# Two-layer mixture-of-experts and memory kernel: the sort moved ahead of TensorE's branch, key features spread around the routing, the selection made in halves, the memory turned next to the tokens

## Chip, core and metric

The kernel runs on one core of one Trainium2 chip. The time is device microseconds of one launch; the kernel before takes 1751.75 us in the median of three runs (1750.61 to 1752.11). The core has TensorE (PE in the rows, its weight load PEld), VectorE (DVE), ScalarE (ACT), GpSimd (POOL) and SyncE (SP), which issues nearly all loads. A name with a q (SPq, DVEq, PEldq) is an engine's sequencer. They meet only at semaphores.

## What is computed

256 tokens of width 1024 in float32. The part around the change is one layer of routed experts, twice in the program:

```python
gp = softmax(ht @ rg_w + rg_b)                    # 4 groups
g_idx, g_prob = argmax(gp), max(gp)
el = (ht @ re_w + re_b).reshape(T, 4, 8)[g_idx]   # 8 experts in the chosen group
top_p, top_i = top_k(softmax(el), 2)
gates = g_prob * top_p / sum(top_p)
order = argsort(expert_ids, stable=True)          # rows sorted by expert
y = (silu(x @ w_gate[e]) * (x @ w_up[e])) @ w_down[e]     # 32 experts, 1024 -> 512 -> 1024
out[token] += y * gate
```

Ahead of layer 0 stands a pooling mixer; between the layers stands a latent attention; after layer 1 a second block (a state-space and mLSTM mixer, cross attention to a memory of 256 rows, a gated feed-forward). The cross attention needs keys and values of the memory: `norm(mem) @ x_wkv`. Its keys (8 features of 128) don't depend on the tokens, so the program works them out in pieces wherever TensorE has time: features 0 to 2 in the routing of layer 0, 3 and 4 in the attention, 5 to 7 in the routing of layer 1.

## The kernel before

Each engine has its own hand-written program. Weights come through a ring of six slabs of 2 MB (`slab`, `place_free`, L549): SyncE issues the load of a slab only when `slabs_done` says that TensorE is done with the slab that held its place. One more slab of each layer, the gate weights of the third expert, is loaded ahead into the arena. In layer 0 the first place is held by the memory's key weights (XK0), freed at the end of the third key feature; the next five by the first slabs of the experts. SyncE has, between the first slabs and the refill, small loads of its own: the router weights of layer 1 (L531 to L534) and two tensors of the state-space mixer (L547).

A layer of experts (`moe`) goes as follows on TensorE (L755 to L945). Filler matmuls (`keep_busy`, one 128x128 by 128 each, two instructions in the profile) bridge waits. X is turned (16 transposes, `turn`, L690), in layer 0 the memory too; ScalarE and VectorE evict the turned features with the norm's gain (L1411, L1761). Then come the logits (L772), in layer 0 a few transposes of vectors (L779, L783), the first key feature (`mem_keys`, L706, eight matmuls of 128x256, each two records of 128x256 in the profile), the counting and ranking matmuls (L792 to L796), and the second key feature. VectorE meanwhile works out group, experts and one-hots (L1801 to L1830), then from the counts each row's position (L1845 to L1854) and the selection matrices: for each of 512 sorted positions and each token a 0 or 1 (`sel`, L1857 and L1860), then diagonals for spreading the gates (L1866), and slots.

Whether an expert has more than 64 rows is known only here, so there are two versions of the experts' code, `long` and `short`. Every engine loads the largest count into a register and branches (PE L934 and L936, ACT L1524 and L1526, DVE L1955 and L1957), with a prefetch hint further up (PE L790, DVE L1843). With this input the short one runs. Inside it TensorE sorts the first 256 rows (`sort(0)`: eight features by two matmuls with `sel`, L803), works out the third key feature (L706) and then the first expert's gate and up (L858). VectorE and ScalarE evict half of the sorted features each (`sorted_out`, L1884 and L1471); VectorE loads two starts (L1900) and copies the first two windows of sorted rows (L1910), which the first expert waits for. The second half of the sort follows beside the first two experts. From there on each expert is gate and up (L858), the turned hidden (L874), the combination of the last expert (L887) and down (L901).

The semaphore `norm_xn` counts normed halves in the order pool, ffn0, mem, ...; the turn of the memory waits for the count of ffn0 and mem. `select_ready` goes up once after the whole selection and once after the diagonals. `xkv_mm`, `xkv_out` order key features against ScalarE's copies out of PSUM (`park_keys`, L1430, and L1515) and their stores (L1434). `slabs_done` is raised at the end of the third feature.

## Time and profile before

| | |
|---|---|
| median of three runs | 1751.75 us (1750.61 to 1752.11) |
| profiled execution | 1746.86 us, span 1745.1 us |
| TensorE | 1629.0 us busy (93%), granted clock 0.99 of full |
| VectorE, ScalarE, GpSimd | 451.1, 232.3, 97.7 us busy |
| loaded | 504 MB from HBM, mean 291 GB/s, in the experts' stretches 426 GB/s |
| layer 0, from the turn of X to the first expert | 30 to 69 us |
| layer 1, the same | 674 to 704 us |

Times in the rows are from the start of the span. In a timeline a row is: start, duration, engine, line, operation, output and inputs, count, and in brackets how long the engine had been idle and what ended it. A row of the chain of waits is start, duration, what. The granted clock (PEclk) is a share of 2.4 GHz: 1.00 or 0.50. A busy TensorE is not one at its peak, as its matmuls overlap and their ends are modelled.

### The profile page before, as it was taken

The numbers are of one execution on the slowest core, as the hardware profiler recorded it, in microseconds if no ns is written. First come the engines' busy times: TensorE is split into PE (matmuls) and PEld (weight loads), VectorE is DVE, ScalarE is ACT, GpSimd is POOL, SyncE is SP. The second block draws the span as 40 slices with busy tenths as digits, with TensorE's granted clock in tenths as the row PEclk, the third lists the DMA queues.
The fourth block names the chain that finished last, engine by engine and source line by source line (L and its number), as shares of the span: only waits on it lengthen the run. The fifth ranks groups of instructions, "written<-read, shape, count | busy, mean of one in ns | idle before, by whom it ended". The sixth has DMA issues, their size and how long they took to land.

```text
span 1745.1 us, 22336 instructions
## 1 busy us (share of the span) xinstructions
PE 1629.0 (93%) x9165; PEld 1013.5 (58%) x9165; DVE 451.1 (26%) x959; ACT 232.3 (13%) x503; POOL 97.7 (6%) x165
## 2 busy tenths in 40 slices
PE   7899999898989999999988888889999998999998
PEld 6654544444446756755444444448577777688843
DVE  4311111111113324131111111124976111244411
ACT  4110100000002121100000000022123012100000
POOL 2300000000000000193000000010000000000000
PEclk9999999999999999999999999999999999999999
DMA  9899999999998442799999999996243441354400
GB/s 335 295 368 426 427 426 426 426 427 426 426 420 290 175 169 97 303 416 426 426 425 426 427 426 426 426 377 227 91 145 118 172 144 50 129 163 154 145 24 24
DMA packets 106756, 508.23 MB, mean 291 GB/s; under 512 B 16874, under 2 KB 46155, under 8 KB 73675
## 3 DMA queue, kind: packets, MB, share of 16 engines
...
HBM read 504.28 MB, written 3.15 MB: 291 GB/s over the span
## 4 chain that ended last, share of the span: by engine, by line
PE 58%; DMA 33%; DVE 6%; ACT 1%; issue 1%; POOL 0%; SPq 0%; DVEq 0%; ACTq 0%; POOLq 0%
DMA ring<-in_w_up 32%; PE PS L858 13%; PE PS L1343 9%; PE PS L1108 4%; PE PS L1353 4%; PE PS L901 4%; PE PS L1119 2%; PE PS L887 2%; PE PS L803 2%; PE PS L1282 2%; PE PS L1292 2%; PE PS L1271 2%; PE PS L1091 2%; PE PS L721 2%; PE PS L706 1%
## 5 line engine op out<-in xcount | busy, mean ns | idle before, releaser
L858 PE MATMUL PS<-ring,arena 128*64 128x256 f32 x4032 | 457.7, 381 | 61.5 <-DMA ring<-in_w_up 50.3
L858 PEld LDWEIGHTS PS<-ring,arena 128*64 128x64 f32 x4032 | 287.9, 137 | 252.1 <-DMA ring<-in_w_up 69.4
L901 PE MATMUL PS<-ring,arena 128*64 128x512 f32 x1024 | 233.8, 598 | 1.2 <-ACT arena L1491 1.2
L1917 DVE TENSOR_TENSOR arena<-PS,arena 128x256 f32<-128x256 f32 x64 | 27.2, 424 | 736.0 <-ACT arena L1483 736.0
L901 PEld LDWEIGHTS PS<-ring,arena 128*64 128x64 f32 x1024 | 68.2, 136 | 157.9 <-issue 157.9
L1343 PE MATMUL PS<-hT,ring 128*128 128x256 f32 x704 | 152.2, 379 | 0.6 <-issue 0.6
L1343 PEld LDWEIGHTS PS<-hT,ring 128*128 128x128 f32 x704 | 133.7, 190 | 18.9 <-issue 0.8
L887 PE MATMUL PS<-arena,hT 64*128 64x512 f32 x512 | 127.2, 615 | 1.9 <-ACT arena L1500 1.9
L1108 PE MATMUL PS<-hT,ring 128*128 128x256 f32 x448 | 100.5, 386 | 1.3 <-issue 1.3
L1108 PEld LDWEIGHTS PS<-hT,ring 128*128 128x128 f32 x448 | 86.2, 194 | 14.7 <-issue 2.9
L1491 ACT ACTIVATE arena<-PS 128x256 f32<-128x256 f32 x64 | 24.6, 384 | 517.7 <-PE PS L874 517.7
L1500 ACT ACTIVATE arena<-PS 128x512 f32<-128x512 f32 x64 | 38.2, 597 | 306.2 <-PE PS L901 306.2
L1353 PE MATMUL PS<-ring,arena 128*128 128x512 f32 x176 | 75.7, 592 | 0.0
L887 PEld LDWEIGHTS PS<-arena,hT 64*128 64x128 f32 x512 | 44.1, 186 | 41.5 <-issue 30.2
L1353 PEld LDWEIGHTS PS<-ring,arena 128*128 128x128 f32 x176 | 33.4, 190 | 41.7 <-issue 41.4
L1929 DVE SCALAR_TENSOR_TENSOR hT<-hT,arena 128x512 f32<-128x512 f32 x64 | 51.4, 803 | 0.2
L2094 DVE TENSOR_SCALAR arena<-PS,VT 128x256 f32<-128x256 f32 x52 | 24.8, 537 | 93.3 <-PE PS L1343 93.2
L2099 DVE SCALAR_TENSOR_TENSOR arena<-PS,VT,arena 128x255 f32<-128x255 f32 (+2 forms) x112 | 46.8, 475 | 1.2
L1400 ACT ACTIVATE XN<-X 128x1024 f32<-128x1024 f32 x18 | 18.9, 1050 | 175.5 <-DVE X L2273 72.7
L803 PE MATMUL PS<-arena,XN 128*128 128x256 f32 x128 | 34.6, 430 | 6.9 <-issue 6.9
L803 PEld LDWEIGHTS PS<-arena,XN 128*128 128x128 f32 x128 | 32.5, 335 | 10.2 <-issue 8.9
L728 PE MATMUL PS<-const 128*128 128x128 f32 x230 | 30.2, 286 | 6.6 <-DMA const<-in_const 6.6
...
## 6 DMA issues: line engine op xcount, KB each, us to landing
...
```

The source lines that it names most:

```text
L721: mm = pe.matmul(PS[:, 1, :], hT[:, k, t * P:(t + 1) * P], w[:, k, :], start=(k == 0), stop=(k == KD - 1))
L803: mm = pe.matmul(PS[:, 4 * half + c // 2, c % 2 * T:(c % 2 + 1) * T], XN_rows[:, t, c, :], sel[:, t, half * T:(half + 1) * T], start=(t == ...
L858: mm = pe.matmul(PS[half * WINDOW:(half + 1) * WINDOW, bank, m * half_f:(m + 1) * half_f], xw[bank][:, k, :], mat[:, k, half * half_f:(hal ...
L887: mm = pe.matmul(PS[:, 4 + 2 * t + half, :], buf[rows, t * P:(t + 1) * P], y2[rows, :], start=first, stop=last, skip_group_check=True)
L901: mm = pe.matmul(PS[half * WINDOW:(half + 1) * WINDOW, 3, :], hidT[:, w, k * WINDOW:(k + 1) * WINDOW], mat[:, k, half * 512:(half + 1) * 5 ...
L1091: mm = pe.matmul(PS[:, 2 + 2 * half + t, :], oT[:, h, t * P:(t + 1) * P], w[:, h, :], start=(h == 0), stop=(h == HEADS - 1))
L1108: mm = pe.matmul(PS[:, b, f % 2 * T:(f % 2 + 1) * T], w[:, k, f * P:(f + 1) * P], x[:, k, :], start=(k == 0), stop=(k == kx - 1))
L1343: mm = pe.matmul(PS[:, 2 * (j % 2) + h, f * T:(f + 1) * T], w[:, k, h, f * P:(f + 1) * P], hT[:, k, :], start=(k == 0), stop=(k == KD - 1))
L1353: mm = pe.matmul(PS[:, 4 + 2 * t + half, :], gF[:, c, t * P:(t + 1) * P], w[:, c - 4 * j, half * 512:(half + 1) * 512], start=(c == 0), st ...
L1500: act.activation(y2, PS[:, 3, :], ACT.Copy).then_inc(g["y_sbuf"], 1)
L1929: dve.scalar_tensor_tensor(gates2, slots[:, 0, :], slot_of[:, w, bass.ds(linear(e, 1, 0), 1)], slots[:, 1, :], ALU.is_equal, ALU.mult).the ...
L2099: ins = dve.scalar_tensor_tensor(v, ps(f)[:, 0:T - back], taps[f][back], v, ALU.mult, ALU.add)
```

## The change

On TensorE, layer 0: 13 filler matmuls for 7 ahead of the turn of X; the turn of the memory waits for two halves less (its norm is counted ahead of ffn0's); the transposes of vectors no longer wait for the memory's evictions and go to PSUM banks 5 and 6; seven of the eight matmuls of key feature 0 stand ahead of the ranking, the eighth and six of feature 1 behind it. Layer 1: half of key feature 5 ahead of the turn of X and half behind it, both in place of filler; feature 6 ahead of the ranking, seven matmuls of feature 7 behind it. In both: the wait for the selection, the hint, the first half of the sort and the rest of the keys stand ahead of the register load and the branch, and no longer in the branch's two bodies. VectorE makes the selection in two halves of 256 positions and raises `select_ready` after the first. ScalarE parks keys after its evictions of the sort in layer 0; in layer 1 feature 5 after its evictions of X, the other two in one copy later.

```diff
--- before.py
+++ after.py
@@ -273,7 +273,7 @@
 
 NORMS = ("pool", "mem", "ffn0", "attn", "ffn1", "first_out", "mix", "cross", "ffn", "out")
 TURNED = ("pool", "ffn0", "mem", "attn", "ffn1", "mix", "cross", "ffn")
-SCALED = tuple(name for name in TURNED if name != "attn")
+SCALED = ("pool", "mem", "ffn0", "ffn1", "mix", "cross", "ffn")
 
 SEMAPHORES = (
 
@@ -696,13 +696,13 @@
                 pe.wait_ge(s["norm_hT_act"], m + 1)
 
 
-            def mem_keys(n, x, fs, bank, col):
+            def mem_keys(n, x, fs, bank, col, ks=range(KD)):
 
                 slab_wait(n)
                 wide = 256 if n == MLA0 + 2 else 384
                 w = slab(n)[:, 0:KD * wide].rearrange("p (k n) -> p k n", k=KD)
                 for i, f in enumerate(fs):
-                    for k in range(KD):
+                    for k in ks:
                         mm = pe.matmul(PS[:, bank, col + i * T:col + (i + 1) * T], w[:, k, f * P:(f + 1) * P], x[:, k, :],
                                        start=(k == 0), stop=(k == KD - 1), skip_group_check=True)
                 return mm
@@ -754,15 +754,20 @@
 
             def moe(layer, name, n0):
                 q = layer
-
-                keep_busy(7, (7, 4)[layer])
+                keys = (XK0, MLA0 + 10)[layer]
+
+                if layer == 0:
+                    keep_busy(7, 13)
+                else:
+                    pe.wait_ge(s["hm_moved"], 2)
+                    mem_keys(keys, hmT, (0,), 0, 0, range(KD // 2))
                 pe.wait_ge(s["x_ready"], MOE_X[layer])
                 turn(X)
                 if layer == 0:
                     pe.wait_ge(s["norm_xn"], TT * (SCALED.index("mem") + 1))
                     turn(memt, 0)
                 else:
-                    keep_busy(3, 6)
+                    mem_keys(keys, hmT, (0,), 0, 0, range(KD // 2, KD)).then_inc(s["xkv_mm"], 1)
                 hT_wait(name)
 
                 pe.wait_ge(s["row_loaded"], 64 * (q + 1))
@@ -773,28 +778,28 @@
                 mm.then_inc(s["logits"], 1)
                 if layer == 0:
                     pe.wait_ge(s["vec2_loaded"], 16 * (len(VEC_PARTS) - FIRST_VECTORS))
-                    hT_wait("mem")
                     for v in range(VEC_TILES):
                         r = min(P, VEC_N - v * P)
-                        mm = pe.transpose(PS[:, 2, v * P:v * P + r], vec_rows[0:r, v, :], ident[0:r, 0:r])
+                        mm = pe.transpose(PS[:, 5, v * P:v * P + r], vec_rows[0:r, v, :], ident[0:r, 0:r])
                     mm.then_inc(s["vec_turned"], 1)
                     pe.wait_ge(s["s5_loaded"], 16 * 3)
                     pe.wait_ge(s["s5_small"], 1)
-                    pe.transpose(PS[:, 3, 0:3 * S5J], s5_rows[0:3 * S5J, :], ident[0:3 * S5J, 0:3 * S5J]).then_inc(s["s5_turned"], 1)
-
+                    pe.transpose(PS[:, 6, 0:3 * S5J], s5_rows[0:3 * S5J, :], ident[0:3 * S5J, 0:3 * S5J]).then_inc(s["s5_turned"], 1)
+
+                ahead = KD - 1 if layer == 0 else KD
                 if layer == 0:
-                    mem_keys(XK0, hmT, (0,), 7, 0)
-                else:
-                    pe.wait_ge(s["hm_moved"], 2)
-                    mem_keys(MLA0 + 10, hmT, (0,), 7, 0)
-                hint = pe.mark_branch_hint_location()
+                    hT_wait("mem")
+                mem_keys(keys, hmT, (layer,), 7, 0, range(ahead))
                 pe.wait_ge(s["route_onehot"], q + 1)
                 pe.matmul(PS[:, 1, 0:EXPERTS], cc("tri_strict"), both[:, 0, :], start=True, stop=True)
                 pe.matmul(PS[:, 1, EXPERTS:2 * EXPERTS], cc("tri_strict"), both[:, 1, :], start=True, stop=False)
                 pe.matmul(PS[:, 1, EXPERTS:2 * EXPERTS], ones, both[:, 0, :], start=False, stop=True)
                 pe.matmul(PS[:, 1, 64:64 + EXPERTS], ones, both[:, 0, :], start=True, stop=False)
                 pe.matmul(PS[:, 1, 64:64 + EXPERTS], ones, both[:, 1, :], start=False, stop=True).then_inc(s["route_rank"], 1)
-                mem_keys((XK0, MLA0 + 10)[layer], hmT, (1,), 7, T).then_inc(s["xkv_mm"], 1)
+                if layer == 0:
+                    mem_keys(keys, hmT, (0,), 7, 0, range(ahead, KD))
+                beside_select = ahead - 1
+                mem_keys(keys, hmT, (layer + 1,), 7, T, range(beside_select))
 
                 def sort(half, pairs=range(KD // 2)):
 
@@ -918,10 +923,6 @@
                                 combine(before(e), windows - 1, windows == 1 and is_first(before(e)))
                             down(e, w, last)
 
-                    pe.wait_ge(s["select_ready"], 2 * q + 1)
-                    pe.wait_ge(s["s5_dt"], 1)
-                    sort(0)
-                    mem_keys((XK0, MLA0 + 10)[layer], hmT, (2,), 6, 0).then_inc(s["slabs_done"], 1)
                     sorted_wait(0)
                     for w in range(windows):
                         gate_up((0, 0), w)
@@ -930,6 +931,17 @@
                     expert_steps(pe, step)
                     combine((EXPERTS // BODY - 1, BODY - 1), windows - 1, last=True)
 
+                pe.wait_ge(s["select_ready"], 2 * q + 1)
+                pe.wait_ge(s["s5_dt"], 1)
+                if layer:
+                    pe.wait_ge(s["xkv_out"], 9)
+                hint = pe.mark_branch_hint_location()
+                sort(0)
+                if layer == 0:
+                    mem_keys(keys, hmT, (1,), 7, T, range(beside_select, KD)).then_inc(s["xkv_mm"], 1)
+                    mem_keys(keys, hmT, (2,), 6, 0).then_inc(s["slabs_done"], 1)
+                else:
+                    mem_keys(keys, hmT, (2,), 7, T, range(beside_select, KD)).then_inc(s["slabs_done"], 1)
                 pe.wait_ge(s["route_done"], q + 1)
                 most = pe.value_load(starts[0:1, EXPERTS:EXPERTS + 1], min_val=0, max_val=T)
                 short, long, after = (f"pe_{part}_{layer}" for part in ("short", "long", "after"))
@@ -1442,6 +1454,9 @@
                 if layer:
                     act.wait_ge(s["hm_moved"], 2)
                 hT_upper(name, ["ffn_norm"], KD * layer)
+                if layer:
+                    act.wait_ge(s["xkv_mm"], 5)
+                    park_keys(5, 1, 0)
                 if layer == 0:
                     hT_upper("mem", ["mem_norm_g_2"], dsts=[hmT], bank=0)
 
@@ -1452,15 +1467,13 @@
                 act.activation(r0[:, 2:4], r0[:, 0:2], ACT.Exp).then_inc(s["route_e2"], 1)
                 if layer == 0:
                     act.wait_ge(s["s5_turned"], 1)
-                    act.activation(lre, PS[:, 3, 0:S5J], ACT.Copy)
-                    act.activation(lim, PS[:, 3, S5J:2 * S5J], ACT.Copy)
-                    act.activation(dt, PS[:, 3, 2 * S5J:3 * S5J], ACT.Exp).then_inc(s["s5_dt"], 1)
+                    act.activation(lre, PS[:, 6, 0:S5J], ACT.Copy)
+                    act.activation(lim, PS[:, 6, S5J:2 * S5J], ACT.Copy)
+                    act.activation(dt, PS[:, 6, 2 * S5J:3 * S5J], ACT.Exp).then_inc(s["s5_dt"], 1)
                     act.wait_ge(s["s5_th"], 1)
                     act.activation(rad, xdt, ACT.Exp)
                     act.activation(sh, th, ACT.Sin, scale=0.5)
                     act.activation(s1, th, ACT.Sin).then_inc(s["s5_sin"], 1)
-                act.wait_ge(s["xkv_mm"], (1, 5)[layer])
-                park_keys((0, 5)[layer], 2, 7)
                 act.wait_ge(s["fgain_loaded"], 16)
                 if layer:
                     act.wait_ge(s["xkv_stored1"], 16 * 2)
@@ -1510,10 +1523,16 @@
                             copy_y(e, w, last)
 
                     sorted_out(0)
-                    act.wait_ge(s["slabs_done"], n0)
-                    f = (0, 5)[layer]
-                    act.activation(xk_out[f][:, 2, :], PS[:, 6, 0:T], ACT.Copy).then_inc(s["xkv_out"], 1)
-                    store_keys(f, 3, (2, 10)[layer])
+                    if layer == 0:
+                        act.wait_ge(s["xkv_mm"], 1)
+                        park_keys(0, 2, 7)
+                        act.wait_ge(s["slabs_done"], n0)
+                        act.activation(xk_out[0][:, 2, :], PS[:, 6, 0:T], ACT.Copy).then_inc(s["xkv_out"], 1)
+                        store_keys(0, 3, 2)
+                    else:
+                        act.wait_ge(s["slabs_done"], n0)
+                        act.activation(xk_out[5][:, 1:3, :].rearrange("p f n -> p (f n)"), PS[:, 7, :], ACT.Copy).then_inc(s["xkv_out"], 1)
+                        store_keys(5, 3, 10)
                     for w in range(windows):
                         if w:
                             copy_hid((0, 0), w - 1)
@@ -1830,7 +1849,7 @@
                 dve.tensor_tensor(both, oh[:, 0], oh[:, 1], ALU.add).then_inc(s["route_onehot"], 1)
                 if layer == 0:
                     dve.wait_ge(s["vec_turned"], 2)
-                    dve.tensor_copy(VT[:, FIRST_ROWS:VEC_N], PS[:, 2, FIRST_ROWS:VEC_N]).then_inc(s["vec_ready"], 1)
+                    dve.tensor_copy(VT[:, FIRST_ROWS:VEC_N], PS[:, 5, FIRST_ROWS:VEC_N]).then_inc(s["vec_ready"], 1)
 
                 dve.wait_ge(s["route_exp"], q + 1)
                 step(dve.tensor_reduce(r0[:, 4:6], gex, AX.X, ALU.add))
@@ -1853,12 +1872,16 @@
                 step(dve.tensor_tensor(own, oh, base[:, None, :, :].to_broadcast([P, TOP_K, TT, EXPERTS]), ALU.mult))
                 step(dve.tensor_reduce(pos[:, :, :, 0], own, AX.X, ALU.add))
 
-                for t in range(TT):
-                    last = dve.tensor_scalar(selb[:, t, :], cc("iota"), pos[:, 1, t, :], None, ALU.is_equal)
-                step(last)
-                for t in range(TT):
-                    last = dve.scalar_tensor_tensor(sel[:, t, :], cc("iota"), pos[:, 0, t, :], selb[:, t, :], ALU.is_equal, ALU.add)
-                last.then_inc(s["select_ready"], 1)
+                for half in range(2):
+                    cols = slice(half * T, (half + 1) * T)
+                    for t in range(TT):
+                        last = dve.tensor_scalar(selb[:, t, cols], cc("iota")[:, cols], pos[:, 1, t, :], None, ALU.is_equal)
+                    step(last)
+                    for t in range(TT):
+                        last = dve.scalar_tensor_tensor(sel[:, t, cols], cc("iota")[:, cols], pos[:, 0, t, :], selb[:, t, cols],
+                                                        ALU.is_equal, ALU.add)
+                    if half == 0:
+                        last.then_inc(s["select_ready"], 1)
 
                 for i, v in enumerate((pos, gat)):
                     for k in range(TOP_K):
```

## Rows read from the trace of the kernel before

**Rows 1.** The chain that ended last, shares of the span by line
```profile
DMA ring<-in_w_up 32%; PE PS L858 13%; PE PS L1343 9%; PE PS L1108 4%; PE PS L1353 4%; PE PS L901 4%; PE PS L1119 2%; PE PS L887 2%; PE PS L803 2%; PE PS L1282 2%; PE PS L1292 2%; PE PS L1271 2%; PE PS L1091 2%; PE PS L721 2%; PE PS L706 1%
```
**Rows 2.** The same chain in order of time: start us, us, what
```profile
194.49 23.54 DMA ring<-in_w_up
...
487.45 25.76 DMA ring<-in_w_up
...
829.37 23.65 DMA ring<-in_w_up
```
**Rows 3.** Busy by stretch: us, PE, PEld, DVE, ACT, POOL, PEclk, DMA, GB/s
```profile
120.00:194.00 74.00, 74.00 (x528) 38.76 (x526) 10.71 (x22) 6.87 (x16) 0.00 (x0) 1.00 1.01 426
```
**Rows 4.** Timeline, SyncE's queue, layer 0
```profile
60.01 2.66 SPq L547 DMA_DIRECT2D arena<-in_s_b_im  x1
69.22 0.34 SPq L574 DMA_DIRECT2D ring<-in_w_up  x1
```
**Rows 5.** Timeline, TensorE, layer 1
```profile
687.00 3.70 PE L706 MATMUL PS<-arena,ring 128*128 128x256 f32 x16
692.61 7.99 PE L803 MATMUL PS<-arena,XN 128*128 128x256 f32 x32 [1.91 <-issue]
...
703.99 7.13 PE L858 MATMUL PS<-ring,arena 128*64 128x256 f32 x64
```
**Rows 6.** Timeline, TensorE, layer 0
```profile
30.05 3.57 PE L690 MATMUL PS<-const,X 128*128 128x128 f32 x16 [2.24 <-DVE X L1783]
34.61 1.97 PE L690 MATMUL PS<-const,arena 128*128 128x128 f32 x16 [0.98 <-DVE XN L1752]
36.41 3.66 PE L772 MATMUL PS<-arena,hT 128*128 128x36 f32 x32
...
40.50 5.37 PE L706 MATMUL PS<-arena,ring 128*128 128x256 f32 x16
45.70 0.30 PE L792 MATMUL PS<-arena,const 128*128 128x32 f32 x2
...
55.44 10.29 PE L803 MATMUL PS<-arena,XN 128*128 128x256 f32 x32 [5.01 <-issue]
```
**Rows 7.** Busy by stretch, the same columns, at and ahead of half clock
```profile
30.20:33.60 3.40, 3.40 (x16) 3.02 (x15) 2.39 (x6) 2.11 (x5) 1.67 (x1) 0.50 1.02 434
...
54.10:60.90 6.80, 5.46 (x13) 4.45 (x14) 0.56 (x3) 0.00 (x0) 5.02 (x26) 0.50 0.71 198
...
1170.90:1173.60 2.70, 0.00 (x0) 0.00 (x0) 2.60 (x5) 2.27 (x7) 2.60 (x3) 1.00 1.05 398
1173.70:1177.10 3.40, 3.35 (x15) 2.94 (x16) 1.64 (x4) 2.31 (x7) 0.51 (x1) 0.50 1.05 388
```
**Rows 8.** Timeline, VectorE, layer 0
```profile
44.18 0.23 DVE L1830 TENSOR_TENSOR arena<-arena 128x64 f32<-128x64 f32 x1
...
46.94 0.19 DVE L1845 COPY arena<-PS 128x32 f32<-128x32 f32 x1 [1.30 <-PE PS L796]
...
48.79 0.88 DVE L1857 TENSOR_SCALAR arena<-const,arena 128x512 f32<-128x512 f32 x2
49.70 1.41 DVE L1860 SCALAR_TENSOR_TENSOR arena<-const,arena 128x512 f32<-128x512 f32 x2
51.03 1.65 DVE L1866 TENSOR_SCALAR arena<-const,arena 128x128 f32<-128x128 f32 x8
...
61.96 1.66 DVE L1884 TENSOR_SCALAR arena<-PS,ffn_gain 128x256 f32<-128x256 f32 x4 [7.23 <-PE PS L803]
```
**Rows 9.** Timeline, VectorE, layer 1
```profile
699.50 1.66 DVE L1884 TENSOR_SCALAR arena<-PS,ffn_gain 128x256 f32<-128x256 f32 x4 [4.80 <-PE PS L803]
701.71 0.76 DVE L1910 COPY arena<-arena 128x512 f32 x2 [0.55 <-ACT arena L1471]
```
**Rows 10.** Lines 936 and 1900, sequencers: duration ns min/median/max, first and last start
```profile
L936 PEldq COMPARE_BRANCH  x2: 3492/4950/6407, 48.9 to 689.0; - x2
...
L1900 DVEq TENSOR_LOAD <-starts x64: 300/303/321, 60.7 to 1138.5; - x64
```

## The prediction

> **What bounds the kernel now.** I read first the chain of work that ended last, as shares of the span: a third of it is the loading of expert weights [rows 1]. That does not say where a microsecond is lost, so the second view is the same chain in order of time. In each of the two mixture layers TensorE leads from its first expert on, and only from 194.49 us (layer 0) and 829.37 us (layer 1) does the chain wait for weights; in layer 0 a piece of 23.54 us and then ten of 25.8 us, the last at 487.45 [rows 2]. The third view is the busy share of the DMA engines by stretch: 1.01 from 120 us on [rows 3]. So the DMA stream runs without a hole from about the fourth expert on, and what it began late it never makes good. It cannot begin earlier because its slots are full: SyncE issues the next slab only at 69.22 us, when TensorE has given the first slot back, and its own small loads keep it until 62.67 us [rows 4]. The number that counts is therefore the time at which the first expert's gate and up matmuls start: 69.1 us in layer 0, just ahead of SyncE's issue [rows 4], and 703.99 us in layer 1 [rows 5]. A microsecond there is a microsecond of the kernel, in each layer; this is what I look for in every part.
>
> **Layer 0, part by part.** (1) Memory turned at once. Before, the filler ends early and TensorE idles 2.24 us, so the 16 transposes of X take 3.57 us at half clock (granted 0.50, 1.2 GHz); the same 16 of the memory take 1.97 us, and wait for the norm of X (0.98 us) [rows 6, 7]. With six more filler matmuls (12 records) and the lower semaphore count the idle stretch goes and both turns run back to back at 0.123 us a transpose: 30.05 + 1.97 + 1.97 = 33.99 us, so the logits start at 34.0 and not 36.41: -2.4 us. The evictions of X follow the faster turn and lie under the memory's. (2) Keys around the routing. The first feature's eight matmuls (16 records) ran from 40.50 for 5.37 us, which kept the rank matmuls until 45.70, though VectorE's one-hots were there at 44.41 [rows 6, 8]. Now seven go ahead: start 38.1, 14 records at 0.216 us (3.70 us for 16 with the last one's drain, [rows 5]) end at 41.1, or at 42.8 if the clock is as low as before (5.37/16 each). The one-hots come at 42.0. I take 42.5 for the rank, -3.2 us. VectorE copies the counts at 43.8 in place of 46.94, -3.1 us. The transposes of vectors, moved ahead of the wait for the memory's evictions and to other banks, cost nothing: those evictions end under the logits. (3) Selection in halves. From the copy of the counts to the end of the selection are 51.11 - 46.94 = 4.17 us [rows 8]. An instruction of 512 columns starts 0.40 us after the last and one of 128 columns 0.20 us (8 in 1.65 us) [rows 8], so some 0.13 us of each is fixed; at 256 columns 0.27 us, and 0.40 us for the two-input one (now 0.67). The first half is ready 0.8 us sooner, and all that VectorE does behind the second half comes 0.65 us later, because four more instructions pay the fixed part, with one more wait between them. Select ready: 43.8 + 3.35 = 47.2 us; the 14 key records beside it end at 46.7. The Trainium skill, page "VectorE: DVE Perf Modes", section "The TRN2 errata", speaks against such a cut: SBUF operands pay a fixed time per instruction, and it advises tiles of 512 elements or more. By the rows above that fixed part is a third of the instruction, not all of it; were it all, the sum would be 1.7 us worse in each layer, which is a rival below. (4) Sort ahead of the branch. Before, TensorE stood 5.01 us at its branch and then sorted at half clock for 10.29 us [rows 6, 7]. Now the sort starts at 47.2 and takes the 8.0 us of [rows 5]: 55.2; two key matmuls and then eight more (20 records, 4.3 us) end at 59.5. The first slot is free then, SyncE at 62.67; the slabs behind it need slots that only the first expert frees, so that does not bind.
>
> (5) What is late next: VectorE's branch. Before, VectorE had done its work at 61.96 - 7.23 = 54.73 us and did its first eviction of the sort at 61.96, though the first quarter of the sort was there at about 55.44 + 10.29/4 = 58.0; in layer 1 it stood 4.80 us in the same place [rows 8, 9]. It loads a register, branches, waits for the code of the short path and loads two more: the first of these at 60.7 us, so they take 1.26 us and all three some 2.0, and the rest, 5.2 and 2.8 us, is the wait for code [rows 10]. The hint that stands well ahead of the branch did not spare it, so moving TensorE's hint costs and gains nothing. TensorE's own two branches took 6.41 and 3.49 us [rows 10]: long where slabs are landing, short where the DMA engines are idle. VectorE now arrives at 54.73 - 3.1 + 0.65 = 52.3 us, deeper in the slab traffic. The new stall is not in the trace: from below 4.80 us, from above until the old 61.96 us (9.7 us). I take 7.7 us, near the 7.23 us of the same layer: 60.0 us. Four evictions (1.66 us) and the first window copy, begun 0.15 us later and 0.38 us long [rows 8, 9], let the first expert start at 62.3 us: **-6.8 us**; with the bounds -8.5 (then TensorE's keys and branch set it) to -4.9.
> TensorE's branch sits now between the keys and the first expert. In layer 1 it began at 689.0 with 1.7 us of key matmuls still queued in the array (they end at 690.70) [rows 5, 10], so I let it begin at 57.8 us here, when most slab traffic is over; 3.5 us give 61.3, under VectorE's 62.3.
>
> **Layer 1.** The keys of the first feature replace filler on both sides of the turn; its first 8 records take 1.7 us at 0.216, the eight filler records 1.0 at 0.123, and half a microsecond of that was idle, so the turn starts some 0.1 us later. ACT's new wait for them, with its parking copy, stands ahead of its table load and the exponentials, which wait for VectorE's maxima, several us later, anyway. The one-hots and the rank stay where they were: 687.0 us. Seven key matmuls end at 690.0, the first half is ready at 690.6, and the sort starts there and not at 692.61: 2.0 us sooner, done at 698.5; one key matmul (0.43 us) follows where eight stood: 699.0. The wait for ACT's copy of bank 0 is long met. But VectorE is 0.65 us later than before: evictions at 699.50 + 0.65 = 700.15, end 701.8, window at 702.0 and ready 702.4, first expert 702.5 against 703.99 [rows 5, 9]: -1.5, with the 0.1 above **-1.4 us**. Most of the gain on TensorE is lost to VectorE's branch. ACT's parking copies, moved behind its evictions of the sort, cost nothing under the gate and up matmuls of the first expert; uncovered it would be one copy.
>
> **The clock.** TensorE would now idle from 59.5 to 62.3 and from 699.0 to 702.5 us ahead of the first expert. A stretch without matmuls of 2.24 us ended in half clock, likewise one of 2.7 us at 1170.9, and the one of 5.01 us was followed by 6.8 us of it; the 1.91 us of layer 1 were not, as the sort of 8.0 us behind them shows against 10.29 [rows 5, 6, 7]. The cost of one fall is 3.57 - 1.97 = 1.6 us [rows 6]. I take one in each layer: **+3.2 us**.
>
> **Sum:** -6.8 - 1.4 + 3.2 = -5.0 us. The profiled execution took 1746.86 us (span 1745.1), which gives 1741.9; it lies 4.9 us under the median of the three runs, so on the median 1751.75 - 5.0 = **1746.7 us**. A measurement of this kernel can tell some 0.2% (3.5 us) from no change.
>
> **Rivals.**
> - The clock holds after one or both idle stretches: -6.6 or -8.2, 1745.1 or 1743.5 us. For it: 1.91 us was harmless; against: every longer one was not. Chance 0.22.
> - The clock stays low twice as long after one or both, as after 50.43 us [rows 7], or TensorE's branch meets the slab traffic (57.8 + 6.4 = 64.2): -3.4 to -1.8, up to 1750.0 us. Chance 0.17.
> - Half-width instructions cost as much as whole ones: no 0.8 us for the sort and 2.3 us, not 0.65, ahead of VectorE's branch; 1.7 us in each layer, -1.7, 1750.1 us. Against it the 0.20 us start to start at 128 columns. Chance 0.04.
> - Slower: VectorE's longer code moves the short path, so that its evictions and the window copies fall into two blocks of code and a second fetch follows the first ahead of the first expert. Price: another such stall, 2.8 us in layer 1 and 5.2 in layer 0 [rows 10]: -5.0 + 8.0 = +3.0, 1754.8 us. It decides from 5 us on. For it: the stalls are the fetch's, by their length in traffic; against: after its branch VectorE ran from its first eviction to the window copies with only a wait for ACT between. The Trainium skill, page "Runtime: NRT & Kernel Launch", section "Instruction fetch mechanics", says that a taken branch outside the held blocks stalls for a fetch; no row shows where the blocks end. Chance 0.05.
> - It does nothing: the weights' stream is not held by the first slots. Against: [rows 3, 4]. 1751.7 us. Chance 0.04.
> The forecast has 0.48. Range: 1743.0, near the undisturbed clock, to 1750.8, which takes in the double low stretches; outside lie the slower rival and the tail of none. Over 0.2% faster: most of the forecast (0.38), the clock that holds, a little of the third: 0.64. Within 0.2%: 0.30. Slower by more: 0.06.
>
> **What would show it.** In layer 0 logits at 34.0, rank near 42.5, sort near 47.2 and about 8 us long, VectorE's first eviction near 60, first expert near 62.3 with a half clock behind it; in layer 1 sort near 690.6 on the old time axis (less what layer 0 gained) and the first expert 1.4 us sooner. The first wait for weights in each layer should move by as much. Wrong if VectorE's stall does not grow with its earlier arrival, if the expert start is set by TensorE's branch, or if the experts' start moves and the wait for weights does not.

## The result and the profile after

The changed kernel takes 1743.16 us in the median of 20 runs (1738.88 to 1750.68), the kernel before 1748.47 us in the same comparison: a ratio of 0.9968, with a 95% interval from 0.9955 to 0.9981, so between 3.3 and 7.9 us faster. The three runs that stood ahead of the prediction (median 1751.75 us) lay 3.3 us above the median of twenty. The profiled execution took 1745.04 us, span 1743.2: only 1.8 us under the profiled one of the kernel before, so the two traces by themselves show less than the medians do.

The two programs start their turns at slightly different times, so I measure each layer from its first transpose of X. The first expert starts 31.61 us behind it in layer 0, where [rows 6] and a first expert at 69.12 gave 39.06; in layer 1 it starts 30.90 us behind it, where it had been 30.02. **The whole gain lies in layer 0.** TensorE's timeline there, to be laid beside [rows 6]:

```profile
start us, us, engine line op out<-in xcount [idle before <-releaser]
29.25 1.97 PE L690 MATMUL PS<-const,X 128*128 128x128 f32 x16 [0.17 <-DVE X L1802]
31.05 1.91 PE L690 MATMUL PS<-const,arena 128*128 128x128 f32 x16
32.80 3.66 PE L777 MATMUL PS<-arena,hT 128*128 128x36 f32 x32
...
36.89 3.29 PE L706 MATMUL PS<-arena,ring 128*128 128x256 f32 x14
40.85 0.41 PE L794 MATMUL PS<-arena,const 128*128 128x32 f32 x2 [0.68 <-DVE arena L1849]
...
45.71 8.01 PE L808 MATMUL PS<-arena,XN 128*128 128x256 f32 x32 [0.46 <-DVE arena L1881]
53.56 4.48 PE L706 MATMUL PS<-arena,ring 128*128 128x256 f32 x20
60.86 8.81 PE L863 MATMUL PS<-ring,arena 128*64 128x256 f32 x64 [2.82 <-DVE arena L1933]
```

Both turns run back to back at full clock, the logits start 3.55 us behind the first transpose (6.36 before), and TensorE idles only 0.46 us ahead of a sort that takes 8.01 us; then come 2.82 us in which TensorE waits for VectorE's window copy (L1933). The first expert's block took 8.81 us where it had taken 7.13 in layer 1 of before [rows 5]. VectorE, to be laid beside [rows 8]:

```profile
42.19 0.19 DVE L1864 COPY arena<-PS 128x32 f32<-128x32 f32 x1 [0.17 <-PE PS L798]
...
44.03 0.62 DVE L1878 TENSOR_SCALAR arena<-const,arena 128x256 f32<-128x256 f32 x2
44.69 0.88 DVE L1881 SCALAR_TENSOR_TENSOR arena<-const,arena 128x256 f32<-128x256 f32 x2
...
58.33 1.66 DVE L1907 TENSOR_SCALAR arena<-PS,ffn_gain 128x256 f32<-128x256 f32 x4 [7.70 <-issue]
60.18 0.78 DVE L1933 COPY arena<-arena 128x512 f32 x2 [0.19 <-issue]
```

VectorE stands 7.70 us between its last work and its first eviction, though the first quarter of the sort is there at 47.7 us. Its sequencer's rows say where it stands (duration in ns, min, median and max, then first and last start; layer 0 is the first):

```profile
L1980 DVEq COMPARE_BRANCH  x2: 86/88/90, 51.4 to 693.4; - x2
...
L1923 DVEq TENSOR_LOAD <-starts x64: 300/304/326, 57.0 to 1136.0; - x64
```

In layer 0 the branch is issued at 51.4 us and the next instruction with a record, a register load, starts at 57.0. Three packets of the instruction queue q14 run in between and none of q8; that fits a wait for VectorE's code, though the view doesn't say whose queue it is. VectorE's branch sets the first expert now. In layer 1 the same two engines, beside [rows 5, 9]:

```profile
672.82 4.30 PE L777 MATMUL PS<-arena,hT 128*128 128x36 f32 x32
676.92 6.51 PE L706 MATMUL PS<-arena,ring 128*128 128x256 f32 x16
...
688.02 8.01 PE L808 MATMUL PS<-arena,XN 128*128 128x256 f32 x32 [0.44 <-DVE arena L1881]
...
700.13 8.58 PE L863 MATMUL PS<-ring,arena 128*64 128x256 f32 x64 [3.67 <-DVE arena L1933]
```
```profile
697.60 1.66 DVE L1907 TENSOR_SCALAR arena<-PS,ffn_gain 128x256 f32<-128x256 f32 x4 [4.95 <-issue]
```

Here too VectorE stands 4.95 us, and TensorE idles 3.67 us for it. Two blocks are slow, the key matmuls behind the logits and the first expert; the granted clock says why. The table of stretches, columns as in [rows 3]:

```profile
61.40:64.80 3.40, 3.40 (x20) 2.38 (x18) 0.00 (x0) 0.00 (x0) 0.11 (x1) 0.50 0.78 81
675.80:682.60 6.80, 6.80 (x20) 5.65 (x20) 4.64 (x32) 0.41 (x2) 0.00 (x0) 0.50 0.00 0
699.70:703.10 3.40, 2.97 (x14) 1.90 (x16) 0.52 (x2) 0.00 (x0) 0.00 (x0) 0.50 0.94 361
```

In this execution half clock follows each idle stretch ahead of a first expert (2.82 and 3.67 us), and it also came at 675.8 with no idle stretch at all. One row was expected to look like [rows 10], that of TensorE's two branches:

```profile
L948 PEldq COMPARE_BRANCH  x2: 399/428/457, 54.9 to 692.7; - x2
```

They took 0.40 and 0.46 us in place of 6.41 and 3.49.

The prediction said that the waits for weights would move as the first experts do. The first wait for weights in layer 1 comes 2.4 us sooner than in [rows 2], which is the first expert's 3.9 us on this axis less the 1.5 that its block is longer:

```profile
826.96 23.66 DMA ring<-in_w_up
```

In layer 0 the chain that ended last doesn't reach back to the weights in this trace, so I take TensorE's own last wait for them, before and after:

```profile
513.26 3.67 PE L858 MATMUL PS<-ring,arena 128*64 128x256 f32 x32 [1.13 <-DMA ring<-in_w_up]
...
508.34 3.67 PE L863 MATMUL PS<-ring,arena 128*64 128x256 f32 x32 [1.13 <-DMA ring<-in_w_up]
```

That is 4.9 us sooner, where the first expert's block ended 6.6 us sooner (76.25 and 69.67 us). In run 1 it was 5.3 for 5.4, in run 3 9.7 for 9.5. In nine of the traces, this one among them, the first wait for weights in layer 0 came at 196 to 202 us and not at 208 to 221, and in these 1.1 to 2.5 us of the earlier start were lost on the way. The reason is open.

### The profile page after: what moved, and what is told of

It is laid out like the page before. It is cut to its first block, busy times and chain, and to the rows that moved or that the text cites. A ratio compares the mean times of both kernels' runs of the same rounds, so it can differ in the third digit from the quotient of the medians.

```text
span 1743.2 us, 22328 instructions
## 1 busy us (share of the span) xinstructions
PE 1630.2 (94%) x9157; PEld 1014.8 (58%) x9157; DVE 451.9 (26%) x967; ACT 232.0 (13%) x503; POOL 97.5 (6%) x165
## 4 chain that ended last, share of the span: by engine, by line
PE 39%; DMA 16%; DVE 3%; ACT 1%; issue 1%; DVEq 0%; ACTq 0%
DMA ring<-in_w_up 16%; PE PS L1355 9%; PE PS L863 6%; PE PS L1120 5%; PE PS L1365 4%; PE PS L1131 2%; PE PS L906 2%; PE PS L1294 2%; PE PS L1304 2%; PE PS L1283 2%; PE PS L892 1%; ACT XN L1412 1%; PE PS L808 0%; DVE arena L2122 0%; PE PS L1332 0%
## 5 line engine op out<-in xcount | busy, mean ns | idle before, releaser
L1952 DVE SCALAR_TENSOR_TENSOR hT<-hT,arena 128x512 f32<-128x512 f32 x64 | 51.4, 803 | 0.2
L1933 DVE COPY arena<-arena 128x512 f32 x64 | 28.2, 443 | 26.5 <-issue 23.0
L879 PEld LDWEIGHTS PS<-const,arena 128*128 128x128 f32 x128 | 20.3, 206 | 24.8 <-issue 24.7
```

The source lines that it names most:

```text
L1952: dve.scalar_tensor_tensor(gates2, slots[:, 0, :], slot_of[:, w, bass.ds(linear(e, 1, 0), 1)], slots[:, 1, :], ALU.is_equal, ALU.mult).the ...
```

## The experiments

Eighteen runs. Runs 1 and 9 are the kernels after and before themselves, 11 and 17 repeat 8 and 3, and the others are one of the two kernels with a small edit. "Moved by 12" means that an engine's later code lies 12 instructions further on, because idle-time instructions were added ahead of it. The table gives the times from a layer's first transpose to the start of its first expert (A) and, in brackets, the length of that expert's first block, which is 7.13 us at full clock; each is one profiled execution. The ratio is to the kernel before, with its interval.

| kernel | A, layer 0 | A, layer 1 | ratio |
|---|---|---|---|
| before | 39.06 (7.13) | 30.02 (7.13) | 1 |
| before, second profile (run 9) | 38.78 (7.13) | 29.45 (7.13) | |
| after | 31.61 (8.81) | 30.90 (8.58) | 0.9968 [0.9955, 0.9981] |
| 1 after again | 31.81 (8.81) | 29.39 (9.68) | 0.9970 [0.9956, 0.9984] |
| 2 selection whole | 30.82 (7.13) | 28.47 (7.13) | 0.9957 [0.9940, 0.9974] |
| 3 VectorE's branch first | 29.51 (7.13) | 26.38 (7.13) | 0.9905 [0.9884, 0.9925] |
| 4 filler ahead of expert | 31.93 (7.13) | 29.11 (7.13) | 0.9941 [0.9919, 0.9963] |
| 5 VectorE's hint late | 31.50 (7.13) | 29.27 (9.97) | 0.9972 [0.9957, 0.9987] |
| 6 TensorE's hint at its old place | 31.94 (8.81) | 29.30 (9.67) | 0.9956 [0.9943, 0.9969] |
| 7 sort alone | 35.16 (7.13) | 29.44 (7.13) | 0.9970 [0.9958, 0.9982] |
| 8 start alone | 32.07 (8.72) | 31.10 (7.13) | 0.9946 [0.9926, 0.9966] |
| 10 code moved by 12 | 34.93 (7.13) | 29.44 (7.13) | 0.9959 [0.9946, 0.9971] |
| 11 start alone again | 31.32 (7.13) | 29.43 (7.13) | 0.9961 [0.9947, 0.9976] |
| 12 start, code not moved | 35.93 (7.13) | 29.44 (7.13) | 0.9976 [0.9963, 0.9988] |
| 13 as 10, no TensorE hint | 42.04 (7.13) | 29.83 (7.13) | 0.9991 [0.9976, 1.0007] |
| 14 after, code moved by 12 | 31.98 (8.81) | 29.20 (9.85) | 0.9949 [0.9932, 0.9967] |
| 15 after, VectorE code moved by 12 | 31.70 (7.13) | 28.75 (7.13) | 0.9966 [0.9949, 0.9982] |
| 16 the same by 48 | 32.65 (10.11) | 28.97 (9.93) | 0.9955 [0.9932, 0.9977] |
| 17 as 3, again | 29.53 (7.13) | 26.38 (7.13) | 0.9912 [0.9893, 0.9931] |
| 18 before with 10 and 3 | 37.03 (7.13) | 29.44 (7.13) | 0.9963 [0.9950, 0.9976] |

**Is VectorE's branch what sets the first expert, and what do the halves cost?** Run 1 is the kernel after unchanged.

> The changed kernel itself, beside the variants of the same call. Theory (the end is set by when the first expert starts in each layer, and that by VectorE's branch): layer 0's first expert 31.6 us after the start of the turn of X as in its first trace, layer 1's 29.0 us after it if the clock stays full around the logits, 30.9 us if it falls there; TensorE idle 2.8 and 3.7 us ahead of them. Rival (the clock's falls around the logits of layer 1 come with the change): half clock at layer 1's logits again. Time 0.995 to 0.998 of the kernel before.

Layer 0 came out as the first time (31.81 us). In layer 1 the logits ran at full clock and the keys behind them at half for a shorter time, 5.39 us for 6.51, and the first expert came at 29.39 us, between the two cases named. Its block took 9.68 us, 1.1 more than in the first trace. Run 2 makes the selection whole again:

```diff
-for half in range(2):
-    cols = slice(half * T, (half + 1) * T)
...
+for t in range(TT):
+    last = dve.tensor_scalar(selb[:, t, :], cc("iota"), pos[:, 1, t, :], None, ALU.is_equal)
```

> The changed kernel with the selection made whole again, everything else kept. Theory (VectorE's branch is the bound): TensorE's sort starts 0.8 us later, but VectorE reaches its branch 0.6 us sooner, so the first expert of layer 1 starts 0.6 us SOONER than in the changed kernel, counted from VectorE's copy of the counts; in layer 0 0 to 0.6 us, as the wait for code grows where it comes earlier. Rival (the sort's start still counts): the first experts 0.8 us later. Total within 1.5 us of the changed kernel either way.

From VectorE's copy of the counts to the first expert it took 17.94 and 14.86 us where the kernel after took 18.67 and 15.62 (18.93 and 15.77 in run 1): 0.7 to 1.0 us less, although its sort starts 0.8 us later behind the counts. The halves bring the sort forward and the branch back, and the branch counts. This rests on the traces; the ratios do not resolve it.

Run 3 moves VectorE's eight diagonals and its slot arithmetic, 1.65 and some 2 us, behind its branch, evictions and window copies:

```diff
-for i, v in enumerate((pos, gat)):
-    for k in range(TOP_K):
...
+def spread_and_slots():
...
 window(*second, start_1)
+spread_and_slots()
```

> The changed kernel with VectorE's diagonals and slots (3.4 us) moved behind its branch, its evictions of the sort and its first two window copies. Theory: VectorE's wait for code then lies under the sort; layer 1's first expert starts about 697.0 instead of 700.13 on the axis of the changed trace (3 us sooner), layer 0's 1.5 to 2.8 us sooner (TensorE's keys end at 58.0), TensorE's idle stretch shrinks to about 1 us and the half clock at the first expert of layer 1 goes (another 1.6 us): 5 to 9 us less than the changed kernel in all. Rival (TensorE's own branch or ScalarE is close behind): first experts less than 1 us sooner. Rival (the weights' stream is bound elsewhere): first experts sooner, total unchanged.

```profile
55.59 1.66 DVE L1909 TENSOR_SCALAR arena<-PS,ffn_gain 128x256 f32<-128x256 f32 x4 [6.95 <-PE PS L808]
...
686.62 1.66 DVE L1909 TENSOR_SCALAR arena<-PS,ffn_gain 128x256 f32<-128x256 f32 x4 [4.26 <-issue]
```
```profile
55.19 4.48 PE L706 MATMUL PS<-arena,ring 128*128 128x256 f32 x20
59.60 7.13 PE L863 MATMUL PS<-ring,arena 128*64 128x256 f32 x64
...
690.86 7.13 PE L863 MATMUL PS<-ring,arena 128*64 128x256 f32 x64 [1.36 <-DVE arena L1935]
```

From VectorE's branch to its next register load it takes 5.6 and 3.1 us, as long as ever, but that now lies beside the sort. The first expert starts 2.1 and some 3 us sooner, with no idle stretch in layer 0, 1.36 us in layer 1 and full clock in both. In layer 1 the window copy now waits 1.90 us for ScalarE's evictions (L1484), which come next. Of all kernels this is the shortest: 1733.68 us beside 1745.08 for the kernel after in the same comparison, a ratio of 0.9905, and 0.9912 the second time (run 17). This version beats both kernels.

> The kernel after with VectorE's diagonals and slots behind its branch, evictions and windows, once more, against the 0.9905 of six runs. Theory: VectorE reaches its branch 3.5 us sooner, the wait for its code (5.6 and 3.1 us) lies beside the sort, first experts 29.5 and 26.4 us behind the turn, no half clock ahead of them, ratio 0.9895 to 0.992. Rival (the first runs were lucky): 0.993 or more.

**What does the clock cost?** Run 4 adds 12 (layer 0) and 15 (layer 1) filler matmuls where TensorE idled ahead of the first expert.

```diff
+keep_busy(5, (12, 15)[layer])
 sorted_wait(0)
```

> The changed kernel with 12 (layer 0) and 15 (layer 1) filler matmuls ahead of TensorE's wait for the sorted windows, 2.9 and 3.7 us at full clock. Theory of the clock: no half clock at the first experts, whose 64 gate and up records take 7.1 us and not 8.6 to 8.8; starts unmoved; 3 us less than the changed kernel. Rival (the falls are from elsewhere): the first experts stay at 8.6 us or more.

```profile
61.39 7.13 PE L863 MATMUL PS<-ring,arena 128*64 128x256 f32 x64 [0.46 <-DVE arena L1934]
...
698.13 7.13 PE L863 MATMUL PS<-ring,arena 128*64 128x256 f32 x64 [0.18 <-issue]
```

The starts stay, the blocks are 7.13 us again. Against 8.81 and 8.58 that is 1.7 and 1.5 us, and up to 3.0 in related kernels (10.11 us in layer 0 of run 16). The median is 1741.14 us beside 1745.08 for the kernel after in the same comparison, though the two intervals overlap. The fall is not certain after such a gap: there was none after 2.60 us idle (run 5, layer 0), 2.41 (run 10, layer 0), or 2.96 and 3.73 (run 15, both layers), which is as long as in the kernel after.

**What made TensorE's branch short?** Runs 5 and 6 move the prefetch hints, VectorE's to just ahead of its diagonals, TensorE's back to where it was.

```diff
-hint = dve.mark_branch_hint_location()
 dve.wait_ge(s["route_rank"], q + 1)
...
+hint = dve.mark_branch_hint_location()
 for i, v in enumerate((pos, gat)):
```

> The kernel after, with VectorE's prefetch hint no longer ahead of its wait for the ranks but just ahead of the diagonals, 24 instructions before the branch; nothing else differs. Theory A (a hint works when it stands close ahead of the branch and the engine is not waiting behind it, as TensorE's now does): the branch to its first register load shrinks from 5.7 and 3.0 us to under 1 us in both layers, the first eviction then follows the first quarter of the sort, and the first expert starts 3 to 5 us sooner in layer 0 and 1 to 3 us in layer 1: ratio to before 0.992 to 0.995. Theory B (VectorE's code is fetched only at the branch wherever its hint stands): stall, first expert and time as in the kernel after, ratio 0.997. In between: the fetch starts at the later hint and part of it is covered, by the 4 us or so that the diagonals and slots take.

```diff
-hint = pe.mark_branch_hint_location()
 sort(0)
...
+hint = pe.mark_branch_hint_location()
 pe.wait_ge(s["route_onehot"], q + 1)
```

> The kernel after, with TensorE's prefetch hint back where the kernel before had it, ahead of its wait for the one-hots; the sort stays ahead of the branch. Theory A (the place of the hint decides: ahead of several waits it brings no fetch): TensorE's branch takes 3.5 to 6.5 us again, from about 55 us in layer 0 it ends near 60 to 61.5, and the first expert starts 0 to 1 us later than in the kernel after, layer 1 from 693.0 to 696.5, hidden. Theory B (the hint works now because 8 us of sort lie between hint and branch, or because the fetch finds less traffic): the branch takes 0.4 us here too. The time: within 0.1% of the kernel after by either, at most 1 us more by A.

Theory A, that the place of the hint decides, fell in both. VectorE's eviction still came after 7.50 and 4.91 us, and TensorE's branch took 0.40 and 0.45 us with its hint at the old place. Runs 7 and 8 then take one part of the change alone.

```diff
+pe.wait_ge(s["select_ready"], 2 * q + 1)
+pe.wait_ge(s["s5_dt"], 1)
+sort(0)
+mem_keys((XK0, MLA0 + 10)[layer], hmT, (2,), 6, 0).then_inc(s["slabs_done"], 1)
 pe.wait_ge(s["route_done"], q + 1)
```

> The kernel before with one part of the change: the sort and the third key feature stand ahead of TensorE's branch. Fillers, keys, selection and hints as before. Theory (each layer is set by the later of VectorE's branch and of sort plus keys): layer 0 sort at 51.3 for 8.0 us, eviction at 62, first expert at 64.3 (before 69.1), so -4.8 us; layer 1 sort 1.1 us sooner, but eight key matmuls behind it keep the array until about 703.1 on the old axis, -0.9 us; no half clock ahead of the first experts, since the idle is under 2 us: together -5.7 us, ratio 0.9967, as much as the whole change. Rival (the earlier selection was needed too, and the move alone only exchanges the branch's wait for the keys'): 0 to -2 us, ratio 0.999 to 1.0. It also tells whether the half clock around the logits of layer 1, which the kernel after shows and the one trace of before does not, comes with the keys in place of the filler: by that theory none here.

```diff
-SCALED = tuple(name for name in TURNED if name != "attn")
+SCALED = ("pool", "mem", "ffn0", "ffn1", "mix", "cross", "ffn")
...
-keep_busy(7, (7, 4)[layer])
+keep_busy(7, (13, 4)[layer])
```

> The kernel before with one part of the change: the memory is normalised and turned straight behind X in layer 0, with 13 filler matmuls in place of 7. Theory: no half clock at the turns, logits 2.4 us sooner, TensorE at its branch 2.4 us sooner; its stall there in the slab traffic is 6.4 us or somewhat more, and the sort stands behind it, so first expert -1.0 to -2.4 us, ratio 0.9987 to 0.9994. Rival (the stalls end when the traffic ends, whatever the arrival): 0, ratio 1.000.

The sort alone gave the ratio that was expected, with its branch at 0.40 us. In layer 0 it gave 3.9 us where 4.8 had been expected; in layer 1 0.6 us against the first profile of the kernel before and nothing against the second. The start alone was the surprise: at most 2.4 us had been expected, and it gave as much as the whole change, with 32.07 us in layer 0, because TensorE's branch there took 1.75 us. Neither the turn nor the filler has to do with the branch, except that six more filler matmuls move TensorE's later code by 12 instructions. The half clock around layer 1's logits came here too (4.46 us for the logits, 6.34 for the keys behind them), where layer 1's keys are as before. Runs 9 to 12 follow up the short branch.

> The kernel before itself, a second profiled execution of it. It tells what belongs to the program and what to one execution. Theory A (TensorE's two branch stalls of 6.41 and 3.49 us belong to the program, by where its code lies in the fetched blocks): 6 to 7 and 3.3 to 3.6 us again, first experts 39 us and 30 us behind the first turn of their layer. Theory B (they were that execution's): another length, under 2 us in at least one layer. The half clock around the logits of layer 1 may or may not come: if it does, it is no part of the change.

```profile
L936 PEldq COMPARE_BRANCH  x2: 462/3322/6183, 48.2 to 688.8; - x2
```
```profile
54.54 10.60 PE L803 MATMUL PS<-arena,XN 128*128 128x256 f32 x32 [4.84 <-issue]
...
691.32 8.03 PE L803 MATMUL PS<-arena,XN 128*128 128x256 f32 x32 [0.74 <-DVE arena L1860]
```
```profile
681.10:684.50 3.40, 3.40 (x9) 2.67 (x9) 3.05 (x24) 0.41 (x2) 0.00 (x0) 0.50 0.00 0
```

So in the kernel before the stall of layer 0 belongs to the program (6.18 and 6.41 us), that of layer 1 does not: 0.46 us here. Half clock in layer 1's keys also comes before the change.

> The kernel before with six more filler matmuls (12 instructions) in the idle stretch at TensorE's start (10.1 to 11.3 us), where they cost nothing: all of TensorE's code behind them lies 12 instructions further on, and nothing else differs. Theory A (the place of the branch in the fetched blocks of code decides whether its code is there): the branch takes under 2 us in layer 0 and 0.4 us in layer 1 as in the kernel with the layer-0 start alone, the sort starts with the selection, first expert -3 to -5 us in layer 0 and -1 us in layer 1, ratio 0.9965 to 0.998. Theory B (the place does not matter): stalls 6.4 and 3.5 us, ratio 1.000.

```diff
-keep_busy(7, 8)
+keep_busy(7, 14)
 pe.wait_ge(s["vec_loaded"], 16 * FIRST_VECTORS)
```
```profile
L936 PEldq COMPARE_BRANCH  x2: 358/1153/1948, 48.5 to 686.9; - x2
```
```profile
50.78 8.02 PE L803 MATMUL PS<-arena,XN 128*128 128x256 f32 x32 [0.78 <-DVE arena L1860]
58.63 3.62 PE L706 MATMUL PS<-arena,ring 128*128 128x256 f32 x16
64.66 7.13 PE L858 MATMUL PS<-ring,arena 128*64 128x256 f32 x64 [2.41 <-DVE arena L1910]
```

**Six filler matmuls in an idle stretch at the start of the program, and nothing of the change, gave 0.9959**, as much as the whole change. The branch took 1.95 us, less than the selection still needed, so the sort started with it, at full clock.

```profile
q8 instruction: 1, 0.02, 0.7%
...
q8 instruction: 1, 0.02, 1.5%
```

The first row is the kernel before from 44 to 53.5 us; from 44 to 52.7 there is none, so the packet starts some 4 us behind the start of the branch (48.9 us). The second is run 10 from 44 to 48.4 us, so there it starts ahead of the branch (48.5 us). In runs 8, 9, 11 and 12 too the branch ended 2 to 3 us behind the start of such a packet. The long branches of TensorE in layer 0 are waits for code.

> The layer-0 start alone (memory turned straight behind X, 13 fillers) once more, against the 0.9946 of its six runs. Theory: the 0.9946 is right in sign and a little lucky in size, 0.995 to 0.997, for its first experts start 7.0 and 3.4 us sooner behind the kernel's start than before, of which an added half clock takes some back. If 0.9946 holds, this one part gives as much as the whole change. Rival: it gives 0.998 to 0.999, the 2.4 us of the turn alone.

Run 12 adds to run 8's edit:

```diff
-keep_busy(7, 8)
+keep_busy(7, 5)
...
-keep_busy(7, 7)
+keep_busy(7, 4)
```

> The layer-0 start alone, but with the six added filler matmuls taken from the two earlier groups of fillers (8 to 5 and 7 to 4), so that all code behind the turn lies where it lay in the kernel before. Theory A (place of the code): the branch stalls 5 to 6.5 us from about 46 us in layer 0 and 3.5 us in layer 1, sort and first expert 2 to 4 us later in layer 0 and 1 us in layer 1 than with the start alone: ratio 0.997 to 0.999. Theory B (place does not matter, an earlier arrival or the execution does): stalls of 1.8 and 0.4 us, and the ratio of the start alone.

```profile
L936 PEldq COMPARE_BRANCH  x2: 462/3272/6082, 44.8 to 688.4; - x2
```
```profile
51.08 5.02 PE L803 MATMUL PS<-arena,XN 128*128 128x256 f32 x11 [4.69 <-issue]
57.10 5.40 PE L803 MATMUL PS<-arena,XN 128*128 128x256 f32 x21 [1.00 <-issue]
```

The start alone gave 0.9961 the second time. With its later code put back where it lay, the branch took 6.08 us again, the first part of the sort came at half clock, and 3.9 to 4.6 us of the start's gain in layer 0 were gone. The ratio was 0.9976; its interval overlaps that of 0.9961, so the finding rests on the traces, which agree from both sides. Run 13 leaves out TensorE's hint in the moved program, and run 14 moves the code of the kernel after.

```diff
-hint = pe.mark_branch_hint_location()
...
-pe.br_cond(most <= WINDOW, short, long).branch_hint(hint)
+pe.br_cond(most <= WINDOW, short, long)
```

> The kernel before with its code 12 instructions further on, as in the run that moved it, and TensorE's prefetch hint taken out. Theory A (the block with the branch's target is fetched by running on in sequence, and the hint is idle): the fetch record lies again shortly ahead of the branch in layer 0 (47.9 against 48.5 us there), the branch takes 2 to 3.5 us, in layer 1 0.4 us, ratio 0.996. Theory B (the hint brings the block, and the place of the code only decides whether it can): without it the fetch follows the branch by 1 us in layer 1 and by 4 us in layer 0, stalls 3.5 and 6.4 us, first experts 4 us and 0.6 us later, ratio 0.999 to 1.000.

```profile
L935 PEldq COMPARE_BRANCH  x2: 3304/4642/5981, 52.9 to 693.6; - x2
```

> The kernel after with the same six filler matmuls in TensorE's idle start: the place of its code moved by 12 instructions. Theory (in this kernel the sort lies ahead of the branch and covers the fetch wherever it comes; VectorE's branch is what is late): TensorE's branch 0.4 to 0.5 us in both layers, first experts 31.6 and 29.4 to 30.9 us behind the turn, ratio as the kernel after, 0.996 to 0.998. Rival (the place matters here too): a branch of 2.5 us or more in one layer, or another time by over 0.2%.

Without the hint the stalls of 5.98 and 3.30 us are back and the gain is gone, 0.9991. So the hint most likely does bring the code, and the place of the code decides whether it can. One thing keeps that from being shown outright: the hint is an instruction itself, so without it the branch of layer 0 lies one instruction further forward than in run 10, and this was not tried apart. In layer 1, with the code unmoved and the hint in place, the branch took 3.49 us in one trace and 0.46 in two (runs 9 and 12). The kernel after does not depend on where its code lies: 0.39 and 0.46 us when moved. Runs 15 and 16 put 12 and 48 small memsets at VectorE's idle start.

```diff
+for i in range(12):
+    dve.memset(diag[:, i // 32, i // 8 % 4, i % 8 * 16:i % 8 * 16 + 16], 0.0)
 dve.wait_ge(s["x_loaded"], 16)
```

> The kernel after with twelve small memsets at VectorE's start, where it idles for 11 us: VectorE's code lies 12 instructions further on. Theory A (the place decides for VectorE as for TensorE, and 12 suffice): branch to first register load under 2.5 us in layer 0 (5.7) and under 1 us in layer 1 (3.0), first experts 3 us and 2 us sooner, ratio 0.994. Theory B (12 don't suffice, or VectorE's target is never there): 5.6 and 3.0 us as now, ratio 0.997.

> As the last, with 48 memsets. Theory A (place): if 12 did not do, 48 may, with the same marks: stalls under 2.5 and 1 us, ratio 0.994. Theory B (VectorE's fetch is always asked for by the branch itself): 5.6 and 3.0 us in both runs, ratio 0.997; then only work put behind the branch helps.

```profile
59.38 1.66 DVE L1909 TENSOR_SCALAR arena<-PS,ffn_gain 128x256 f32<-128x256 f32 x4 [7.85 <-issue]
...
694.45 1.66 DVE L1909 TENSOR_SCALAR arena<-PS,ffn_gain 128x256 f32<-128x256 f32 x4 [5.00 <-issue]
```

These two rows are run 15's; run 16 had 7.96 and 4.59 us. VectorE's stall depends neither on the hint's place, by the one that was tried, nor on the code's, by these two distances. Of what was tried only work put behind the branch hid it. Run 18 gives the kernel before that edit and the moved code:

> The kernel before with two things that are no part of the change: its TensorE code 12 instructions further on, and VectorE's diagonals and slots behind its branch, evictions and windows. Start, keys, selection and the place of the sort as before. Theory (the parts of the change are worth little while VectorE's branch is late, and much once it is not): sort starts with the selection near 50.8 us and its eleven and a half microseconds with the eight key matmuls behind it end at 62.3, so the first expert starts at 62.3 (64.66 with the shift alone), 32.5 us behind the turn, and in layer 1 29.4 us behind it as with the shift alone, since the keys end there too: ratio 0.994 to 0.9955, some 6 us above the kernel after with the same edit. Rival (that edit gives all by itself): 0.991 to 0.993.

The profiled execution had half clock from 34.8 to 48.4 us, through logits, keys and routing, so its 37.03 us say little of the sort. From the counts to the first expert it took 15.64 us in both layers (18.16 and 15.64 with the moved code alone), and in each the key matmuls behind the sort set the start. The ratio of 0.9963 is that of the moved code alone (0.9959) and above the 0.994 to 0.9955 that had been expected: the 2.5 us of layer 0's trace don't show in the time, for a reason that stays open. In the kernel after the same edit brought some 10 us.

## Why the prediction was right or wrong

The change in time was forecast at -5.0 us and measured at -5.6 (-7.9 to -3.3). The time of 1746.7 was 3.5 us high, since the base of three runs lay 3.3 us high; the range took 1743.16 in with 0.2 us to spare. For the profiled execution 1741.9 us was forecast and 1745.04 measured. The reason given for the gain was in part wrong, and that the total fits is partly luck. **Two steps failed: the -1.4 us of layer 1, where the runs show nothing gained, and the premise that TensorE's long branch is the price of slab traffic which its hint can't spare, where they show a wait for code that 12 instructions elsewhere remove.** The paragraphs below take the steps in turn.

**Layer 0, steps 1 to 4: the times held.** Behind the first transpose: logits 3.95 us forecast, 3.55 measured; counts 13.75 and 12.94; selection to select ready 3.35 and 3.37; sort 8.0 and 8.01; keys behind it 4.3 and 4.32. The start's part was put at 2.4 us; the logits came 2.8 us sooner behind the turn (2.5 against run 9), and run 12, with the start alone, has 3.1 us at the first expert, 39.06 - 35.93 (2.9 against run 9). The halves were to cost 0.65 us behind the selection; run 2 has 0.7 to 1.0. The Trainium skill, page "VectorE: DVE Perf Modes", section "The TRN2 errata", speaks of a fixed cost per instruction. The one-input instructions of 256 columns took 0.31 us each (0.62 for two) where those of 512 took 0.44, so the fixed part is real here and not the whole.

**Step 5, VectorE's stall: held.** 7.7 us forecast, 7.70 measured, and 7.50 to 7.96 in three related kernels. That it grows with an earlier arrival, as the prediction asked, does not show between the two kernels: the second profile of the kernel before has 7.66 us where the first has 7.23. But late arrivals shorten it: from the branch to the register load it took 4.7 us in run 7 (branch at 56.5 us) and 3.2 in run 13 (59.6), where all others have 5.2 to 6.1 (branch at 47.9 to 55.5). The first expert was forecast 32.25 us behind the turn and came 31.61 to 31.98 us behind it in four executions. The term of -6.8 us measured -7.2 to -7.5 in the kernel's own trace, by which of the two profiles before is taken.

**"The hint that stands well ahead of the branch did not spare it, so moving TensorE's hint costs and gains nothing": wrong in its premise.** It carried VectorE's case over to TensorE. By run 13 against run 10 TensorE's hint is worth 4 us in layer 0, unless the code lies as it did in the kernel before. The 6.41 us had been read as the price of a branch in slab traffic that only moving the sort could take off the path. Moving the sort does take it off (run 7, 3.9 us in layer 0), but so do 12 instructions in idle time ahead (run 10, 4.1 us). The forecast time did not hang on it, since VectorE's branch is next and needs the same time either way: with 3.5 us or 0.40 for TensorE's branch, the first expert waits for VectorE. But the gain of layer 0 is no proof of the moved sort: run 10 and run 11 reach ratios of 0.9959 and 0.9961 without it.

**Layer 1, -1.4 us: not there.** The first expert came 30.90 us behind the turn, and 29.39, 29.30 and 29.20 in runs 1, 6 and 14, against 30.02 and 29.45 before. The step rested on [rows 5], where the sort stood 1.91 us idle behind the branch of 3.49 us in [rows 10]; the second profile of the same kernel has 0.74 and 0.46 us. What the earlier sort could give, VectorE's 4.95 us took: from the copy of the counts to the first expert it was 15.62 us, where the two profiles of the kernel before have 16.79 and 15.65.

**The clock: right in layer 0, too low in layer 1.** 1.6 us each were forecast; the first block was 1.7 us longer in layer 0, and 1.5 to 2.7 in layer 1. Run 4 takes both back and reads 0.9941. The argument that every stretch over 1.91 us had been followed by half clock did not last: 2.60, 2.96 and 3.73 us were not, and in run 9, the kernel before itself, 2.23 us ahead of the memory's turn left its 16 transposes at 1.97 us. The half clock at 675.8, which kept the counts 1.7 us longer behind the turn than in run 1, belongs to no part of the change, as runs 8 and 9 show it without layer 1's changes (there for 3.4 us in run 9).

Sum by layer from the traces, up to the end of the first expert's first block: layer 0 46.19 to 40.42, -5.8; layer 1 37.15 (36.58 in run 9) to 39.48 (39.07 in run 1), +1.9 to +2.9; together -2.9 to -3.9, at or just under the low edge of what was measured (-3.3). The two profiled executions of the kernel before, at 1746.86 and 1743.97 us, lie 1.6 and 6.0 us under their medians. Much of such a difference lies behind both layers: from the last wait for weights in layer 1 to the end the twenty traces have 595.2 to 600.1 us, in no order of the kernels. Where the rest of the gain lies stays open. So does which addresses make the hint fail: one distance was tried.

Of the rivals, none took place as a whole. The clock that holds was seen in run 15, not in the kernel's own profiles. The clock that stays low longer was seen for the kernel after in layer 1 alone, in runs 1, 6 and 14 (2.5 to 2.7 us). The stall ahead of the window copies did not come twice: VectorE ran from its evictions to the windows with 0.19 us between. On the fetch the Trainium skill's page "Runtime: NRT & Kernel Launch", section "Instruction fetch mechanics", says that code is refilled in blocks and that a taken branch to a block not held stalls; the runs agree in kind, with 6.08 to 6.41 us at one place and 0.61 to 3.48 at another 12 instructions on, with the same hint.
